# Last attention of a two-block transformer: projections in three fp32r products, gate sums by a scan during the first group

## The diff under test

For the last attention alone, ScalarE copies each third of a group's weights (128x1024) to fp32r as a high part, and VectorE takes the rest as a low part; the activations are split in the same way once. Each q, k or v is then 24 fp32r matmuls of 256 columns in place of 8 fp32 ones: high by high, high by low, low by high. The parts of group g + 1 are made during group g: the high part of q after the evacuation of q, those of k and v after that of v; the low part of q after the evacuation of k, those of k and v between the maxima and the wait for the exponentials. The gate logits are made transposed (16 heads by 256 tokens), with w_fg as the weights, and summed by two scans on VectorE while group 0 is projected; PE turns the sums back behind that group's projections, and the wait for the spread sums moves to the first softmax. The waits of the loads follow the low parts.

```diff
@@ -109,6 +109,8 @@
         whi, wlo = [whi0[:, :], whi1[:, :]], [wlo0[:, :], wlo1[:, :]]
+        qhi = [whi0[:, 0:D], whi0[:, D:2 * D], whi1[:, 0:D]]
+        qlo = [wlo0[:, 0:D], wlo0[:, D:2 * D], wlo1[:, 0:D]]
         sb("big_after_splits", [P, SLOTS * SLOT - R_ACC - 2 * KD * T - 8 * D])
@@ -187,9 +189,9 @@
         bias_row = OT[0:8, 0:2, :].rearrange("p k t -> p (k t)")[:, 0:384]
-        lf = part(3328, 32).rearrange("p (t h) -> p t h", t=2)
-        lfb = part(3392, 32).rearrange("p (t h) -> p t h", t=2)
-        bfg = part(3424, 16)
+        lf = LNC[0:16, 0, 256:512]
+        lfb = LNC[0:16, 0, 512:768]
+        bfg = LNC[0:16, 0, 768:769]
         cumT = LNC[:, 0, 0:32].rearrange("p (t h) -> p t h", t=2)
...
@@ -344,7 +349,10 @@
                     for s in range(2):
-                        sp.wait_ge(qkv_done, i * 2 + (NG * p + s - 1))
+                        if p == 2:
+                            sp.wait_ge(part_low, i * 6 + (3 * s - 3))
+                        else:
+                            sp.wait_ge(qkv_done, i * 2 + (NG * p + s - 1))
                         att_weights(p, i * 2 + s, i, s)
...
@@ -522,6 +533,24 @@
+            def qkv_split(g, before_v):
+
+                for c, b in enumerate((0, 1, V_BANK[2])):
+                    if c == 2:
+                        last.then_inc(qk_done, 1)
+                        before_v()
+                        pe.wait_ge(v_evac, g + NG * 2)
+                    pe.wait_ge(part_low, g * 3 + (c + 1))
+                    hi, lo = (w[c].rearrange("p (k n) -> p k n", k=KD) for w in (qhi, qlo))
+                    for k in range(KD):
+                        mm(bank(b, T), hi[:, k, :].bitcast(F32R), xs[:, k, 0, :].bitcast(F32R), start=(k == 0),
+                           stop=False)
+                        mm(bank(b, T), hi[:, k, :].bitcast(F32R), xs[:, k, 1, :].bitcast(F32R), start=False,
+                           stop=False)
+                        last = mm(bank(b, T), lo[:, k, :].bitcast(F32R), xs[:, k, 0, :].bitcast(F32R), start=False,
+                                  stop=(k == KD - 1))
+                last.then_inc(qkv_done, 1)
+
             def turn_vectors():
@@ -588,6 +617,13 @@
                    skip_group_check=True).then_inc(r_done, 1)
+
+            def turn_gate_sums():
+
+                pe.wait_ge(ncum_ready, 1)
+                for t in range(TT):
+                    last = pe.transpose(bank(5, 16, at=t * 16), ncumR[:, t * P:(t + 1) * P], ident[0:16, 0:16])
+                last.then_inc(cum_done, 1)
@@ -619,7 +655,12 @@
-                qkv(p, g, half, s, before_v)
+                if p == 2:
+                    qkv_split(g, before_v)
+                    if first:
+                        turn_gate_sums()
+                else:
+                    qkv(p, g, half, s, before_v)
                 if p == 0 and first:
...
@@ -830,19 +871,10 @@
             def forget_gates():
-                for t in range(TT):
-                    for k in range(KD):
-                        last = mm(bank(4, 16, at=t * 16), XT[:, k, t * P:(t + 1) * P], wfg[:, k, :],
-                                  start=(k == 0), stop=(k == KD - 1))
+                pe.wait_ge(small_loaded, 32)
+                for k in range(KD):
+                    last = mm(bank(4, T, slice(0, 16)), wfg[:, k, :], XT[:, k, :], start=(k == 0), stop=(k == KD - 1))
                 last.then_inc(flog_done, 1)
-                pe.wait_ge(flog_dve, 2)
-                mm(bank(5, 16), uinc[:, :], lf[:, 0, :], start=True, stop=True)
-                mm(bank(5, 16, at=16), ones[:, :], lf[:, 0, :], start=True, stop=False)
-                mm(bank(5, 16, at=16), uinc[:, :], lf[:, 1, :], start=False, stop=True)
-                mm(bank(6, P, slice(0, 16)), lf[:, 0, :], uinc[:, :], start=True, stop=True)
-                mm(bank(6, P, slice(0, 16), at=P), lf[:, 0, :], ones[:, :], start=True, stop=False)
-                mm(bank(6, P, slice(0, 16), at=P), lf[:, 1, :], uinc[:, :], start=False,
-                   stop=True).then_inc(cum_done, 1)
@@ -861,6 +893,7 @@
                     forget_gates()
+                    pe.wait_ge(xlo_ready, 2)
                 attention(1 + L)
@@ -917,6 +950,11 @@
+            def part_split_high(g, half, s, c):
+
+                act.wait_ge(att_w[s], half * 48 + (48 * (NG // 2) * 2 + 48))
+                fn(qhi[c].bitcast(F32R), G[:, s, c * D:(c + 1) * D], ACT.Copy).then_inc(part_high, 1)
+
             def evacuate(p, g):
@@ -969,8 +1007,11 @@
-            def step(p, g, s, first):
+            def step(p, g, half, s, first, last=False):
+                ahead = (g + 1, half + s, 1 - s)
                 evacuate(p, g)
+                if p == 2 and not last:
+                    part_split_high(*ahead, 0)
                 if not first:
@@ -979,6 +1020,9 @@
                     value_rows(p, g, s)
+                elif not last:
+                    part_split_high(*ahead, 1)
+                    part_split_high(*ahead, 2)
                 if p == 1:
@@ -989,11 +1033,14 @@
             def attention(p):
-                step(p, 0, 0, True)
-                step(p, 1, 1, False)
-                with act.Fori(1, NG // 2) as i:
+                step(p, 0, 0, 0, True)
+                step(p, 1, 0, 1, False)
+                with act.Fori(1, NG // 2 - (p == 2)) as i:
                     for s in range(2):
-                        step(p, i * 2 + s, s, False)
+                        step(p, i * 2 + s, i, s, False)
+                if p == 2:
+                    step(p, NG - 2, NG // 2 - 1, 0, False)
+                    step(p, NG - 1, NG // 2 - 1, 1, False, last=True)
                 if p == 1:
@@ -1054,10 +1101,15 @@
             for L in range(2):
+                if L == 1:
+                    act.wait_ge(fgu_done, FT)
+                    part_split_high(0, 0, 0, 0)
+                    act.dma_start(bfg, a["b_fg_2"].rearrange("a h -> h a")).then_inc(bfg_loaded, 16)
                 squares(x_row, (x_updated, 4 * L + 1), (x_updated, 4 * L + 2))
-                columns(2 + 2 * L, gsc[:, L, 0:8], shc[:, L, 0:8])
+                columns(2 + 2 * L, gsc[:, L, 0:8], shc[:, L, 0:8], split=(L == 1))
                 if L == 1:
-                    act.dma_start(bfg, bcast(a["b_fg_2"][0])).then_inc(small_loaded, 16)
+                    part_split_high(0, 0, 0, 1)
+                    part_split_high(0, 0, 0, 2)
                     act.wait_ge(flog_dve, 1)
...
@@ -1134,6 +1186,11 @@
                 tt(wlo[s].bitcast(F32R), G[:, s, 0:2 * D], whi[s], ALU.subtract).then_inc(wlo_ready, 1)
+
+            def part_split_low(g, s, c):
+
+                dve.wait_ge(part_high, g * 3 + (c + 1))
+                tt(qlo[c].bitcast(F32R), G[:, s, c * D:(c + 1) * D], qhi[c], ALU.subtract).then_inc(part_low, 1)
@@ -1151,7 +1208,7 @@
-            def softmax(p, g):
+            def softmax(p, g, between=None):
                 dve.wait_ge(sc_done, g + (NG * p + 1))
@@ -1161,6 +1218,7 @@
                 else:
+                    dve.wait_ge(ncum_loaded, 16)
                     for t, at, w, wk in ((1, 0, T, T), (0, 512, P, P)):
@@ -1172,6 +1230,8 @@
                     n = 4
+                if between is not None:
+                    between()
                 dve.wait_ge(exp_ready, g + (NG * (p // 2) + 1))
@@ -1197,12 +1257,24 @@
-            def step(p, g, s, first):
+            def parts_low(g, s):
+                part_split_low(g + 1, 1 - s, 1)
+                part_split_low(g + 1, 1 - s, 2)
+
+            def step(p, g, s, first, last=False):
                 if p == 2:
                     evacuate(p, g)
+                    if not last:
+                        part_split_low(g + 1, 1 - s, 0)
+                    if first:
+                        dve.wait_ge(cum_done, 1)
+                        ts(cumT, bank(5, 32).rearrange("p (t h) -> p t h", t=2), -1.0, None, ALU.mult)
+                        dve.drain()
                     value_rows(p, g, s)
...
                     softplus_sum(g)
+                elif p == 2 and not last:
+                    softmax(p, g, lambda: parts_low(g, s))
                 else:
@@ -1214,9 +1286,12 @@
                 step(p, 1, 1, False)
-                with dve.Fori(1, NG // 2) as i:
+                with dve.Fori(1, NG // 2 - (p == 2)) as i:
                     for s in range(2):
                         step(p, i * 2 + s, s, False)
+                if p == 2:
+                    step(p, NG - 2, 0, False)
+                    step(p, NG - 1, 1, False, last=True)
                 if p == 2:
@@ -1457,21 +1532,23 @@
                     dve.memset(kab, 0.0)
-                columns(2 + 2 * L, gsc[:, L, 0:8], shc[:, L, 0:8])
+                columns(2 + 2 * L, gsc[:, L, 0:8], shc[:, L, 0:8], split=(L == 1))
                 if L == 1:
-                    dve.wait_ge(small_loaded, 48)
+                    columns_low(4)
+                    part_split_low(0, 0, 0)
```

(37 more changed lines are left out.)

## The computation

```python
h = modulate(rmsnorm(x, g_mix_pre[i]), sh_a, sc_a)
qkv = jnp.einsum('bsd,de->bse', h, w_qkv[i])
q, k, v = (split_heads(t) for t in jnp.split(qkv, 3, axis=-1))
...
f_logit = jnp.einsum('bsd,dh->bhs', h, w_fg[j]) + b_fg[j][None, :, None]
log_f = jax.nn.log_sigmoid(f_logit.astype(jnp.float32))
o = forgetting_attention(q, k, v, log_f)

def forgetting_attention(q, k, v, log_f):
    """softmax_s( q_t.k_s/sqrt(d) + sum_{s<j<=t} log f_j ), causal (s <= t)."""
    cum = lax.cumsum(log_f, axis=2)
    ...
        z = jnp.einsum('bhqd,bhkd->bhqk', qb, kb).astype(jnp.float32) * scale
        decay = cum[:, :, q0:k_end, None] - cum[:, :, None, :k_end]
        logits = jnp.where(s_idx <= t_idx, z + decay, -jnp.inf)
        p = jax.nn.softmax(logits, axis=-1)
        outs.append(jnp.einsum('bhqk,bhkd->bhqd', p.astype(vb.dtype), vb))
```

## The kernel as it stood

| | before |
|---|---|
| median time | 1968.28 us |
| profiled execution | 1972.06 us, span 1970.3 us |
| PE busy | 1783.2 us (91%) |
| PEld busy (weight loads, overlap PE) | 1037.4 us (53%) |
| DVE busy | 881.8 us (45%) |
| ACT busy | 505.9 us (26%) |
| L522 PE, projections of all three attentions, x1152 | 270.7 us, mean 394 ns |
| L522 weight loads, x1152 | 225.0 us, mean 198 ns |
| L697 PE, fp32r with 256 columns, x704 | 199.7 us, mean 284 ns |
| L697 weight loads, x704 | 135.4 us, mean 192 ns |

### One profiled run, no edit

The page is one execution under the profiler, slowest core; times in us unless marked ns, Lnnn a source line. Parts: engine busy times, 40 slices in busy tenths (PEclk is TensorE's granted clock), DMA queues, the critical chain, the costliest instruction groups (busy, mean ns, idle before and its releaser), DMA issues.

```text
span 1970.3 us, 22885 instructions
## 1 busy us (share of the span) xinstructions
PE 1783.2 (91%) x8107; PEld 1037.4 (53%) x8107; DVE 881.8 (45%) x1606; ACT 505.9 (26%) x702; POOL 21.6 (1%) x66
## 2 busy tenths in 40 slices
PE   4888699999999999999999997988899979879997
PEld 3774533333333333333333335764788868738886
DVE  0776412321332232132132134765788723337886
ACT  1120011221222122122122123551334322223432
POOL 0000000000000000000000000000000000000000
PEclk7999599999999999999999997998899979989999
DMA  7997589999999999999999992994466343606662
GB/s 183 276 327 301 198 352 429 428 427 429 427 427 429 426 428 428 426 429 428 427 429 427 428 386 85 309 350 147 138 184 189 114 132 108 201 22 189 185 185 81
DMA packets 244471, 586.79 MB, mean 298 GB/s; under 512 B 9940, under 2 KB 208924, under 8 KB 219708
## 3 DMA queue, kind: packets, MB, share of 16 engines
q1 hardware_dynamic: 239888, 580.42, 77.8%
q10 hardware_dynamic: 4556, 6.04, 1.3%
HBM read 583.78 MB, written 2.64 MB: 298 GB/s over the span
## 4 chain that ended last, share of the span: by engine, by line
issue 90%; DVE 4%; DMA 3%; PE 1%; POOL 1%; DVEq 1%; ACT 0%; POOLq 0%; ACTq 0%
DVE ps L1195 3%; DMA bias_scratch<-att_cols 2%; PE ps L672 1%; DMA scratch<-bias_scratch 1%; POOL stats L473 1%; DVE ps L1192 0%; DMA x_cols<-in_rel_bias 0%; ACT scratch L961 0%; DVE big L1197 0%; POOLq L472 0%; DVEq L1159 0%; DVE stats L1160 0%; DVE scratch L1180 0%; DVEq L1196 0%; DVE x_rows L1277 0%
## 5 line engine op out<-in xcount | busy, mean ns | idle before, releaser
L803 PE MATMUL ps<-big,scratch 128*64 128x512 f32 x2048 | 450.9, 596 | 7.9 <-DMA big<-in_moe_w_gate_up 6.7
L1435 DVE TENSOR_TENSOR scratch<-ps,scratch 128x512 f32<-128x512 f32 x32 | 22.2, 693 | 674.6 <-PE ps L810 674.6
L803 PEld LDWEIGHTS ps<-big,scratch 128*64 128x64 f32 x2048 | 146.4, 138 | 306.7 <-issue 286.3
L522 PE MATMUL ps<-x_cols,group_weights 128*128 128x256 f32 x1152 | 270.7, 394 | 15.7 <-DMA group_weights<-in_a_w_in 12.6
L694 PE MATMUL ps<-x_split,w_split 128*128 128x512 f32 x704 | 254.8, 404 | 11.2 <-DVE x_split L1124 5.6
L825 PE MATMUL ps<-big,scratch 128*64 128x512 f32 x1024 | 226.8, 595 | 31.0 <-DVE y_rows L1412 31.0
L522 PEld LDWEIGHTS ps<-x_cols,group_weights 128*128 128x128 f32 x1152 | 225.0, 198 | 51.4 <-DMA group_weights<-in_a_w_in 10.3
L697 PE MATMUL ps<-x_split,w_split 128*128 128x256 f32 x704 | 199.7, 284 | 0.0
L825 PEld LDWEIGHTS ps<-big,scratch 128*64 128x64 f32 x1024 | 70.7, 137 | 166.5 <-issue 127.9
L694 PEld LDWEIGHTS ps<-x_split,w_split 128*128 128x128 f32 x704 | 134.7, 191 | 44.9 <-issue 11.9
L697 PEld LDWEIGHTS ps<-x_split,w_split 128*128 128x128 f32 x704 | 135.4, 192 | 1.6
(11 more groups left out here) (294 smaller groups left out, 1560.2 us busy)
## 6 DMA issues: line engine op xcount, KB each, us to landing
big<-in_moe_w_gate_up SPq DMA_DIRECT2D x128, 2048.0 KB, 21.8
big<-in_moe_w_down SPq DMA_DIRECT2D x64, 2048.0 KB, 18.2
big<-in_w_mod SPq DMA_DIRECT2D x32, 1536.0 KB, 7.7
group_weights<-in_w_qkv SPq DMA_DIRECT2D x48, 512.0 KB, 6.9
group_weights<-in_w_ffn_gate SPq DMA_DIRECT2D x44, 512.0 KB, 4.0
group_weights<-in_w_ffn_up SPq DMA_DIRECT2D x44, 512.0 KB, 5.3
group_weights<-in_w_ffn_down SPq DMA_DIRECT2D x44, 512.0 KB, 4.7
group_weights<-in_a_w_in SPq DMA_DIRECT2D x24, 512.0 KB, 9.1
```

The source lines that it names most:

```text
L522: last = mm(bank(b, T), w[:, c, k, :], XT[:, k, :], start=(k == 0), stop=(k == KD - 1))
L803: last = mm(bank(n, HALF, slice(CAP * c, CAP * (c + 1))), xeT[:, k, :], slot[k][:, c * D + n * HALF:c * D + (n + 1) * HALF], start=(k == 0 ...
```

## Measured

Run time stayed within half a per cent, down by 0.34%.

The changed kernel took 1963.2 us (median of 12 runs, 1959.75 to 1967.63) against 1969.08 us before (12 runs): a ratio of 0.9966 with a 95% interval from 0.9958 to 0.9974, so 5 to 8 us faster. The forecast was 1955.5 us.

A forecast was written before the change was run, and what follows sets the result against it. The prediction took PE to set the last attention's pace, with VectorE's low part of k adding a wait. Some 7.5 us over seven periods and 4 us at the start, called 12 to 13 us together, gave 1955.5 us, range 1948.5 to 1962.5.

The forecast's parts named there:

- 12 to 13 us: Whole kernel: the forecast's total gain, from shorter group periods and an earlier start of the last attention.
- The step that failed: Start of last attention: sums still arrive at 1614 us, first decay addition starts there instead of 1619.4, k 4 us earlier.
- the forecast's terms of 2.5 and 1.22 us: Last attention: maxima end 2.5 us after the first decay addition starts; one low part on VectorE takes 1.22 us.
- The two terms of the forecast, 7.5 and 4 us: Last attention: 7.5 us gained over seven group periods, and second group's k starting some 4 us earlier.
- a period of 12.6 us: Last attention: time from one group to the next, 1.1 us less than the 13.65 us before.
- PE's own work: Last attention: 8.5 us for 72 products and about 3.3 us for scores, transposes and values, 11.8 us a group.
- the low part of k some 0.4 us behind PE's arrival: Last attention: next group's k can start 6.4 us behind the last projection; PE reaches it after some 6 us.
- the probabilities: Last attention: 1.2 us later on VectorE, partly hidden behind the exponentials, ready about when k is done.
- The forecast's rival: Last attention: weight loads don't hide under 256-column matmuls, 3.3 us more a group, 1991 us; slower given 0.07.
- The rest of the kernel: Everything outside the last attention: should not move.

The follow-up runs named there:

- the gate part alone: Kernel before the change plus only transposed gate logits, scans and later wait for the sums; projections stay unsplit fp32: 1962.93 us, ratio 0.9959.

## Review

### Why the prediction was right in the middle of the stage and wrong at its start

**The main cause.** The change gained 5.9 us (5 to 8 us by the interval) and not 12 to 13 us, because the start of the last attention gained nothing. There the first softmax waits for the gate sums, which go through DRAM. Splitting the weights releases the first group's buffer early, and the loads of the third group, 1.57 MB, fill the DMA engines just then: the 16 KB write got its first packet through when the load was nearly over, and landed 4.58 us after its issue in place of 1.46 us. With those loads alone held back until the sums had come, the write took 1.45 us again and the kernel 1959.3 us, against 1963.1 us for the changed kernel beside it.

**The step that failed.** It was that the sums, still going through DRAM, would arrive about when they did, so that the first decay addition could start 5.4 us earlier and k of the second group 4 us earlier. Times in both kernels are counted here from one event ahead of the stage, the start of the low part of the feed-forward part's last activations. The sums were first used 38.9 us after it before (1614.0 less 1575.1 us) and 43.6 us after it now (1617.8 less 1574.1 us): 4.8 us later, 3.1 us in the write's landing and 1.7 us in the read. They were ready as early as before, as their write was issued 30.2 us after that event in both; only the way through DRAM was longer. So k of the second group starts after 47.3 us in both kernels (about 1622.4 less 1575.1 us before, 1621.4 less 1574.1 us now): none of the 4 us came, although the first projections started 5.5 us earlier (24.0 us after the event in place of 29.6). With the loads held back k starts after 43.7 us, 3.6 us earlier. The chain behind the arrival was right: k starts 3.7 us behind the first decay addition in both kernels with the products, as the forecast's terms of 2.5 and 1.22 us make it. (It wrote 1618.2 us for this; 1614 us and these terms make 1617.7.) The wait of the loads was in the diff, on the low parts in place of the projections, and what an earlier load would meet was not asked.

**The sum.** The two terms of the forecast, 7.5 and 4 us, make 11.5 us; it said 12 to 13 us and named no term for the rest.

**The fp32r products.** The forecast was a period of 12.6 us for a group in place of 13.65 us, and some 7.5 us over the stage. Measured are 12.45 us and 7.8 us; the later groups before lay 13.75 us apart, so a group saves 1.3 us, six times from the second decay addition to the output projection. The products of 256 columns followed each other after 0.12 us. An fp32 matmul of the kernel before was two instructions of 0.22 us each, so three fp32r products take 0.36 us for 0.44 us. The Trainium skill (FP8 and Floating Point Precision, TensorE Precision Notes) has true fp32 as four passes through the array; the ratio of 0.44 to 0.12 us, 3.7, nearly agrees if an fp32r product is one pass.

**What was to pace a group.** The forecast put PE's own work at 11.8 us a group, the low part of k some 0.4 us behind PE's arrival (its terms make 0.2 us), and the probabilities about at the end of k, for a sum of 12.6 us. Measured is a wait of 0.16 us before k, and 0.3 us more than usual from the last product of q to the first of k: the mechanism is there, and it costs less. The probabilities cost nothing: in the third group PE goes from k to them without a wait, and the reciprocals came 0.3 us later behind the decay addition than before, not 1.2. PE's own work is then some 12.1 us: 72 products at 0.12 us are 8.6 us and not 8.5, and the first step of q, k and v is longer. That 12.6 us came so near is in part luck, as the waits were put too long and the work too short.

**The way to a slower kernel.** The forecast's rival was that weight loads don't hide under matmuls of 256 columns, which would have cost 3.3 us a group. With 0.12 us from one product to the next they hide, although one load's record is 0.19 us long.

**The rest of the kernel.** It was to stay as it was: from the start of the output projection to the end are 245.4 us before and 245.5 us after.

**What is left.** With the loads held back the kernel gained 10.0 us, still less than forecast. Three losses of the changed kernel's start remain in that one against the gate part alone: the sums' write goes out 3.2 us later, behind the splits; the read took 8.3 us where 7.3 us passed without the splits; and PE idles over 5 us before k, then runs at the lower clock. The read's extra 1.0 to 1.6 us is one late part of it: in all three profiles with the products a 16 KB transfer of instructions runs during the read and the last closing packet starts 1.2 to 1.5 us behind the other 15; in the two without the products that transfer comes later and no packet is late. This cause is argued, not shown. PE's wait before k comes from VectorE's order and not from the sums alone: VectorE stood idle for 4.7 us ahead of the changed kernel's first decay addition, while the high parts of k and v were done at 1612.7 us, 5 us before it. Their low parts, 2.35 us together, stand behind the maxima in its order. Put into that idle time they might free up to 2 us (an estimate: the transposes of the first group came 7.9 us behind its decay addition, and 5.7 us behind it with the gate part alone); no run tried it.

### What to carry to other kernels

When a buffer comes free earlier, look at what its next load will meet on the DMA engines: a small transfer that an engine waits for can lose more there than the early load brings. Here the early load brought nothing: from the second decay addition to the output projection it was 84.9 us with and without it. Two good parts of a change needn't add up; the gate part alone was worth as much (1962.9 us) as both together (1963.1 us), and holding one load back brought part of their sum (1959.3 us). Three fp32r products in place of one fp32 matmul paid here where PE's stream is dense, 1.3 us a group, as the engines that make the parts kept within 0.16 us of it. When work of an engine moves, look at which wait stands ahead of it in that engine's order: the low parts here waited behind the sums that they don't need.

### What the runs showed of the hardware

A 16 KB write to DRAM landed after 1.4 us with the DMA engines free and after 4.5 to 4.6 us behind a load of 1.57 MB that another engine had issued 3 us earlier. The Trainium skill (DMA: Bandwidth & Descriptors, Issuing engines are not separate DMA queues) states that transfers issued by different engines run on the same DMA engines and interleave. The trace agrees that the two delay each other, and the price here was 3.1 us; but they hardly interleaved: no packet of the write ran before 1607.54 us, when 0.07 MB of the load were left. In the kernel with the gate part alone the load was the later one, issued 3.2 us after the 2 MB read, and its first packet ran at 1608.84 us, behind the start of the read's last (1608.67 us). In these cases what was issued first went first.

After 5.3 us without matmuls PE's granted clock was 0.51 for 2.9 us in the changed kernel, and 0.50 for 3.7 us after 5.6 us in the one with the loads held back. A shorter stand was followed by the same: PE had run at 1.00 from 1598 to 1607 us, then stood for 2.44 us, and from 1609.7 to 1614.1 us the clock was 0.61, with products 0.21 us apart. After the 0.90 us stand with the gate part alone it stayed at 1.00.
